# Hymba layer on eight cores: other ring slots for the key and value weights, and a later load of the cached keys and values

## The chip, the cores and the metric

The kernel runs on the 8 cores of one Trainium2 chip, one program on each, with no traffic between cores. The time is device microseconds of the slowest core. TensorE multiplies, VectorE, ScalarE and GpSimd do the elementwise work, and SyncE (SP) issues every DMA.

## The reference

One decoder layer for a prompt of 1024 tokens and 8 samples of 8 new tokens with 1024 cached positions each.

```python
h = _rms_norm(x, attn_norm_g)
z = h @ w_in                                   # 1024 -> q | k | v (512 each) | a | gate (512 each)
q = _rms_norm(q.reshape(N, T, N_HEADS, HEAD_DIM), q_norm_g)
k = _rms_norm(k.reshape(N, T, N_HEADS, HEAD_DIM), k_norm_g)
attn, k_state, v_state = attend(q, k, v)       # dilated windows, 8 heads of 64
u = a * jax.nn.sigmoid(g)
c = _causal_depthwise(concatenate([conv_left, u]), conv_w, conv_b)      # 31 taps
c = jax.nn.silu(_layer_norm(c, conv_ln_g, conv_ln_b))
x = x + concatenate([attn, c]) @ w_out
h = _rms_norm(x, ffn_norm_g)
x = x + (jax.nn.silu(h @ w_gate) * (h @ w_up)) @ w_down                 # 1024 -> 2816 -> 1024
```

The outputs are the new x of both groups, the keys and values (those of the samples behind the copied caches), and the last 30 columns of u.

## The kernel before

Each core owns 128 prompt tokens (every second one of a quarter) and one sample's 8 tokens, 136 columns; for keys and values it also computes the earlier prompt tokens that its queries look at, 712 columns in all, in six tiles (`TILES`, t = 0 to 5). Tile 4 has 72 columns, the others 128. Nothing is exchanged.

**Two parts of each number.** Activations and weights are used as a high part (rounded to float32r) and a low part (the rest), and a product is three matmuls: high by high, high by low, low by high. The weights come as a stream of 94 pieces of 128 x 1024 float32, 512 KB each: 0 to 7 are a and gate of the convolution, 8 to 11 queries, 12 to 15 keys, 16 to 19 values, 20 to 27 the output projection, then the FFN. SP loads piece n into `raw` (6 buffers) once the low part of piece n - 6 has been cut. ScalarE's `high(n)` (L779) copies it, rounding, into a slot of the ring; `low(n)` subtracts that from the raw piece, on VectorE (L1031) or, for the pieces of `LO_POOL` (0, 9, 11, 13, 15, 16, 19 and some later ones), on GpSimd (L393). `high(n)` waits until TensorE has used the piece that had the slot: `w_used` counts the pieces that TensorE has finished, in order.

**The ring.** `ring` has 6 slots and `ring_x` 3 more. `ring_x` lies where `ckT` and `cvv` (the cached keys and values, 1,536 KB each) lie, and these where x's raw copy `xr` was. So the first 26 pieces use 6 slots, piece n in slot n % 6, and slots 6 to 8 join at piece 26, when the sample's attention has used the cache. Key piece 12 has slot 0, and value piece 18 comes next in it; 13 and 19 share slot 1 in the same way.

**The stage of the change.** `keys(t)` and `vals(t)` (L541 to L543, 24 matmuls each) compute one tile against four pieces; all four pieces are used by every tile, so the key pieces come free during `keys(5)` alone. TensorE's order is keys(0) to keys(5) with `turn_keys(t - 2)` (transposes, L562) behind each from t = 2, then vals(0), turn_keys(4), vals(1), turn_keys(5), `ln_sums(2)` (L653, the mean over channels for the convolution's norm), vals(2), the second `ln_sums`, `sample_scores` (L579, needs `ckT`), vals(3), and the attention with further `vals`.

VectorE runs, in one written order, per tile `key_meansq(t)` (L1179, L1183), taps of the convolution (L1123, channels 0 to 255), and `key_norm(t)` (L1189, L1194), which makes `kn`; between them stand the query norm (L1208, L1212), the low parts, and, after the last tap, the channel sums (L1285) that `ln_sums(2)` needs. ScalarE runs `key_squares`, `take_keys` (L889), `key_root` (L884), the products of the taps of channels 256 to 511 (L863, into 12 buffers), and the high parts. GpSimd adds these products up (L412, joins L415), with `low(19)` put in at tap number 49 of its 62. VectorE's channel sums wait for its last join.

SP issues in order: x and pieces 0 to 17, the masks, `ckT` and `cvv` (once x's parts and squares are done), pieces 18 to 21, eight copies of the caches to the outputs (512 KB each), pieces 22 to 25, and so on.

Of the kernel before, what the change touches and what calls it, by code (L numbers as in the profile page):

```python
# [14 lines left out]
KT = D // P  # L15
# [5 lines left out]
CT = DC // P  # L21
TAPS = 31
# [29 lines left out]
NT = len(TILES)  # L52
# [11 lines left out]
N_AG, N_Q, N_K, N_V, N_O = 0, 2 * CT, 2 * CT + NPAIR, 2 * CT + NPAIR + 4, 2 * CT + NPAIR + 8  # L64
# [4 lines left out]
RING, MORE = 6, 3  # L69
N_MORE = N_O + RING  # L70


def ring_slot(n):

    if n < N_MORE:
        return n % RING, n - RING
    return (*range(RING, RING + MORE), *((N_O + i) % RING for i in range(RING)))[(n - N_MORE) % (RING + MORE)], \
        n - RING - MORE


# [7 lines left out]
DVE_CT = 2  # L88
# [7 lines left out]
def layer(nc, w_stream, xT, small_d, mats_d, stT, mask_p, mask_s, kT_c, v_c, cache_k, cache_v,  # L96
          yT_out, ko, vo, uo, so, nk_old, nv_old):
    with ExitStack() as ctx:
# [85 lines left out]
        ckT = place("ckT", [P, NPAIR, CK])  # L184
        cvv = place("cvv", [P, NPAIR, CKT * P])
# [16 lines left out]
        def bank(b, n=512, off=0):  # L202
            return ps[:, b * 512 + off:b * 512 + off + n]

        small_in, mats_in, st_in, mk_in, ck_in, cv_in, y_in = (sem(f"{x}_in") for x in (
            "small", "mats", "state", "masks", "cached_k", "cached_v", "residual"))
        xa_in, xb_in = [sem(f"xa_in{j}") for j in range(4)], [sem(f"xb_in{j}") for j in range(4)]
        raw_in = [sem(f"raw_in{r}") for r in range(RAWS)]
        w_hi, w_lod, w_lop, w_used = sem("w_hi"), sem("w_lo_by_vector"), sem("w_lo_by_pool"), sem("w_used")
# [107 lines left out]
        def _(sp):  # L317
# [9 lines left out]
            def copy_cache(i):  # L327
                rows = slice((i // 2) * 256, (i // 2 + 1) * 256)
                dst, src = ((nk_old, cache_k), (nv_old, cache_v))[i % 2]
                sp.dma_start(dst[rows, :], src[rows, :]).then_inc(s_cp, 16)  # L330
# [18 lines left out]
            sp.dma_start(mkp[:], mask_p).then_inc(mk_in, 16)  # L349
            sp.dma_start(mks[:], mask_s).then_inc(mk_in, 16)  # L350

            sp.wait_ge(xb_lo, KT)
            sp.wait_ge(x_sq, KT)
            sp.dma_start(ckT[:], kT_c.rearrange("a p c -> p a c")).then_inc(ck_in, 16)
            sp.dma_start(cvv[:], v_c.rearrange("a p c -> p a c")).then_inc(cv_in, 16)
            for n in range(18, 22):
                piece(n)
            for i in range(8):
                copy_cache(i)
            for n in range(22, 26):  # L360
                piece(n)

# [23 lines left out]
        def _(pool):  # L386
# [11 lines left out]
            def taps(count, low_at={}):  # L398

                nonlocal taps_done  # L400
                for _ in range(count):
                    i = taps_done
                    if i in low_at:
                        low(low_at[i])
                    c, j, w, src, dst = tap_args(DVE_CT * TAPS + i)
                    if j >= 2:
                        pool.wait_ge(cp_p, i + 1)
                        n = (c - DVE_CT) * (TAPS - 2) + j - 2

                        if j >= 4:  # L410
                            pool.wait_ge(cp_a, n - 1)
                        pool.tensor_tensor(dst, dst, prod[:, i % PRODS, :], ALU.add).then_inc(cp_a, 1)  # L412
                    if j == TAPS - 1:
                        pool.wait_ge(cp_a, n + 1)
                        pool.tensor_tensor(cv[:, c, TS:NTOK], cv[:, c, TS:NTOK], cvo[:, c, :], ALU.add).then_inc(cp_m, 1)  # L415
                    taps_done += 1
# [19 lines left out]
            low(13)  # L436
            low(15)
            low(16)
            taps((CT - DVE_CT) * TAPS, low_at={49: 19})
            for n in (22, 24, 26, 27, 28, 29, 30, 32, 34, 36):  # L440
                low(n)

# [328 lines left out]
        def _(act):  # L771
            def high(n):

                act.wait_ge(raw_in[n % RAWS], 16 * (n // RAWS + 1))
                if N_MORE <= n < N_MORE + MORE:
                    act.wait_ge(d_pv, 1)
                elif n >= RING:
                    act.wait_ge(w_used, ring_slot(n)[1] + 1)
                act.activation(cut_piece(n)[:, 0, :], raw[:, n % RAWS, :], ACT.Copy).then_inc(w_hi, 1)  # L779
# [119 lines left out]
            for t in range(NT):  # L899
                key_squares(t)  # L900
                if t >= 2:
                    take_keys(t - 2)
                if t == NT - 2:
                    high(18)
                    high(19)
                prods(4)
                key_root(t)
                if t == 1:
                    act.wait_ge(q_m, 2)
                    act.activation(qm[:], qm[:], ACT.Sqrt).then_inc(q_rt, 1)  # L910
                prods(7 if t < 3 else 4)
# [93 lines left out]
            for f in range(NF):  # L1005
                i = f % 2
# [20 lines left out]
        def _(dve):  # L1027
# [192 lines left out]
                    dve.tensor_copy(qb[r, :, TS * hh:TS * hh + TS], qT[r, :, 0:TS]).then_inc(q_b, 1)  # L1220

            for t in range(NT):
                if t == NT - 2:
                    low(18)
                key_meansq(t)
                taps(4)
                if t == 0:
                    low(17)
                if t == 0:
                    sample_taps()  # L1230
                key_norm(t)
                if t == 1:
                    query_meansq()
                    taps(11)
                elif t in (2, 3):
                    query_norm(t - 2)
                    taps(2)
                elif t == NT - 2:
                    sample_queries()
                else:  # L1240
                    taps(5)
# [99 lines left out]
            for oc in range(KT):  # L1341
                a, b = halves(e_bank(oc))
# [17 lines left out]
            for f in range(NF):  # L1360
                i = f % 2
# [150 lines left out]
```

## Time and profile before

| | us |
|---|---|
| median of 3 runs (lowest to highest) | 304.81 (304.64 to 305.93) |
| the profiled execution | 304.61 |
| its span, slowest core (core 2) | 302.8 |
| spans of the 8 cores | 301.5 to 302.8 |
| busy: TensorE, VectorE, ScalarE, GpSimd | 283.7, 235.8, 193.4, 124.4 |

By stretches of core 2: VectorE is busy 19.6 to 19.8 of every 20 us from 40 to 100 us, TensorE 16.4 to 17.8 of them; from 120 to 280 us TensorE is busy 19.0 to 20.0 of 20. DMA is nearly silent from 108 to 140 us. A timeline row gives an instruction's start and duration; in brackets stands the idle time ahead of it and what ended it. The matmuls' ends are modelled, so the distance of two starts is the better measure of one. PEclk is the granted clock of TensorE as a share of 2.4 GHz.

### The profile page before, as it was taken

Reading aid. Unit: us, or ns where it says so; the run is one execution under the profiler, and the core shown is the slowest. Engines: PE = TensorE matmul, PEld = TensorE weight load, DVE = VectorE, ACT = ScalarE, POOL = GpSimd, SP = SyncE. Lnnn points to the kernel's source line nnn. Section 1 sums busy time; section 2 is a strip of 40 time slices with the busy share of each in tenths; the row PEclk is TensorE's granted clock in tenths of the full one; section 3 lists DMA queues with packets and bytes.
Section 4 is the critical chain, followed back from the end, with each engine's and each line's share of the span. In section 5 each row is a group of like instructions: output and inputs, shape, how many; then the busy total and the mean of one; then the engine's idle time right before and its main releaser. Section 6 shows DMA issues by size and latency. Waiting matters only on the chain.

```text
span 302.8 us, 5606 instructions; the slowest of 8 cores (301.5 to 302.8 us)
## 1 busy us (share of the span) xinstructions
PE 283.7 (94%) x2068; PEld 257.3 (85%) x2068; DVE 235.8 (78%) x418; ACT 193.4 (64%) x364; POOL 124.4 (41%) x133
## 2 busy tenths in 40 slices
PE   6798995997989699999999998999999999999996
PEld 6698995775756577767889998999999999999996
DVE  1579899999999996343863979999999998674941
ACT  3676958276487554745882596788878876754700
POOL 0307065488395820000545676556655655200000
PEclk9599999799999799999999999999999999999999
DMA  7999966999898400000859996999999999689510
GB/s 149 297 307 302 272 207 189 275 328 246 148 174 222 177 10 0 3 0 0 262 152 96 266 284 191 288 335 333 294 317 291 295 299 281 205 227 308 181 55 18
DMA packets 22619, 62.73 MB, mean 207 GB/s; under 512 B 4152, under 2 KB 9016, under 8 KB 22464
## 3 DMA queue, kind: packets, MB, share of 16 engines
q1 hardware_dynamic: 22592, 62.38, 74.0%
q8 instruction: 16, 0.26, 0.4%
q14 instruction: 11, 0.09, 0.1%
HBM read 61.13 MB, written 5.44 MB: 220 GB/s over the span
## 4 chain that ended last, share of the span: by engine, by line
PE 59%; DVE 24%; DMA 5%; SPq 5%; issue 4%; ACT 3%; DVEq 0%; ACTq 0%
PE ps L471 30%; PE ps L472 11%; DMA raw<-in_w_stream 5%; DVE cv L1123 4%; PE ps L541 4%; PE ps L542 4%; PE ps L543 4%; DVE ring L1031 3%; SPq L325 2%; DVE cvo L1123 2%; PE ps L615 2%; PE ps L648 2%; PE ps L591 2%; DVE x L1036 1%; SPq L322 1%
## 5 line engine op out<-in xcount | busy, mean ns | idle before, releaser
L1031 DVE TENSOR_TENSOR ring<-raw,ring 128x1024 fp32r<-128x1024 f32 x57 | 74.0, 1301 | 10.6 <-ACT ring L779 10.5
L779 ACT ACTIVATE ring<-raw 128x1024 fp32r<-128x1024 f32 x70 | 72.8, 1051 | 14.0 <-DMA raw<-in_w_stream 14.0
L393 POOL TENSOR_TENSOR ring<-raw,ring 128x1024 fp32r<-128x1024 f32 x13 | 33.5, 2588 | 66.6 <-ACT ring L779 66.6
L471 PE MATMUL ps<-h,ring 128*128 128x272 f32 x240 | 58.0, 338 | 1.0 <-DVE gs L1363 1.0
L472 PE MATMUL ps<-h,ring 128*128 128x136 f32 x240 | 54.1, 225 | 0.0
L471 PEld LDWEIGHTS ps<-h,ring 128*128 128x128 f32 x240 | 45.0, 188 | 1.1 <-DVE gs L1363 1.1
L541 PE MATMUL ps<-ring,x 128*128 128x512 f32 (+1 forms) x96 | 40.5, 422 | 5.8 <-DVE ring L1031 3.3
L472 PEld LDWEIGHTS ps<-h,ring 128*128 128x128 f32 x240 | 45.9, 191 | 0.0
L542 PE MATMUL ps<-ring,x 128*128 128x512 f32 (+1 forms) x96 | 39.2, 409 | 0.0
L543 PE MATMUL ps<-ring,x 128*128 128x512 f32 (+1 forms) x96 | 39.0, 406 | 0.0
L453 POOL TENSOR_TENSOR act<-av,act 128x136 fp32r<-128x136 f32 x22 | 21.8, 992 | 18.0 <-ACT act L1003 18.0
L471 PE MATMUL ps<-h,ring_x 128*128 128x272 f32 x112 | 27.7, 338 | 0.6 <-DVE h L1336 0.6
L449 POOL TENSOR_TENSOR s<-sl,r 128x136 f32<-128x136 f32 x22 | 21.9, 994 | 14.8 <-ACT sl L997 14.8
L541 PEld LDWEIGHTS ps<-ring,x 128*128 128x128 f32 (+1 forms) x96 | 17.9, 187 | 11.5 <-DVE ring L1031 4.3
L471 PE MATMUL ps<-act,ring 128*128 128x272 f32 x112 | 26.8, 336 | 0.0
L1031 DVE TENSOR_TENSOR ring_x<-raw,ring_x 128x1024 fp32r<-128x1024 f32 x20 | 25.9, 1302 | 0.4 <-ACT ring_x L779 0.3
L779 ACT ACTIVATE ring_x<-raw 128x1024 fp32r<-128x1024 f32 x24 | 25.0, 1053 | 0.9 <-DMA raw<-in_w_stream 0.9
L472 PE MATMUL ps<-h,ring_x 128*128 128x136 f32 x112 | 25.4, 227 | 0.0
L472 PE MATMUL ps<-act,ring 128*128 128x136 f32 x112 | 25.3, 226 | 0.0
L543 PEld LDWEIGHTS ps<-ring,x 128*128 128x128 f32 (+1 forms) x96 | 18.1, 189 | 5.3
L542 PEld LDWEIGHTS ps<-ring,x 128*128 128x128 f32 (+1 forms) x96 | 18.2, 189 | 4.7
L471 PEld LDWEIGHTS ps<-h,ring_x 128*128 128x128 f32 x112 | 21.0, 188 | 0.9 <-DVE h L1336 0.7
(186 smaller groups left out, 671.9 us busy)
## 6 DMA issues: line engine op xcount, KB each, us to landing
raw<-in_w_stream SPq DMA_DIRECT2D x94, 512.0 KB, 6.8
out_nk_old<-in_cache_k SPq DMA_DIRECT2D x4, 512.0 KB, 26.7
out_nv_old<-in_cache_v SPq DMA_DIRECT2D x4, 512.0 KB, 29.3
xr<-in_xT SPq DMA_DIRECT2D x4, 418.0 KB, 15.0
ckT<-in_kT_c SPq DMA_DIRECT2D x1, 1536.0 KB, 13.9
cvv<-in_v_c SPq DMA_DIRECT2D x1, 1536.0 KB, 18.7
xr<-in_xT SPq DMA_DIRECT2D x4, 294.0 KB, 7.8
y<-in_xT SPq DMA_DIRECT2D x1, 544.0 KB, 7.1
```

The costliest lines, as they stand in the source:

```text
L325: sp.dma_start(xr[:, k:k + n, c0:c1], xT[k:k + n, :, c0:c1].rearrange("k p n -> p k n")).then_inc(done, 16)
L393: pool.tensor_tensor(w[:, 1, :], raw[:, n % RAWS, :], w[:, 0, :].bitcast(F32), ALU.subtract).then_inc(w_lop, 1)
L449: pool.tensor_tensor(s2[:, f % 2, :], sl[:, f % 2, :], r2[:], ALU.mult).then_inc(g_s2, 1)
L453: pool.tensor_tensor(act2[:, f, 1, :], av[:, f % 2, :], act2[:, f, 0, :].bitcast(F32), ALU.subtract).then_inc(g_lo, 1)
L471: pe.matmul(bank(b, N2).rearrange("p (a n) -> p a n", a=2), w_part(n, 0, k), x, start=first, stop=False)
L472: return pe.matmul(bank(b, NTOK), w_part(n, 1, k), x[:, 0], start=False, stop=last)
L541: pe.matmul(out[0:w], h, wh, start=(k == 0), stop=False)
L542: pe.matmul(out[0:w], h, wl, start=False, stop=False)
L543: last = pe.matmul(out[0:w], l, wh, start=False, stop=(k == KT - 1))
L779: act.activation(cut_piece(n)[:, 0, :], raw[:, n % RAWS, :], ACT.Copy).then_inc(w_hi, 1)
L1031: dve.tensor_tensor(w[:, 1, :], raw[:, n % RAWS, :], w[:, 0, :].bitcast(F32), ALU.subtract).then_inc(w_lod, 1)
L1123: dve.scalar_tensor_tensor(out=dst, in0=src, scalar=w, in1=dst, op0=ALU.mult, op1=ALU.add).then_inc(done, 1)
```

## The change

`ring_slot` takes the slots of the first 26 pieces from a table. Key pieces 14 and 15 go to slots 6 and 7 (in `ring_x`, over `xr`), and wait until x's high and low parts and its squares have been made. Value pieces 16 to 19 go to slots 2 to 5, those of pieces 8 to 11, and 20 and 21 to slots 0 and 1, those of 12 and 13. With slots 6 and 7 in use up to the end of `keys(5)`, the loads of `ckT` and `cvv` wait for that (`w_used` at 16) and stand behind the cache copies on SP. `high(18)` and `high(19)` move from tile 4 to tiles 2 and 3 of ScalarE's loop, `low(18)` from ahead of `key_meansq(4)` to ahead of `key_meansq(3)`, and `low(19)` from tap 49 to tap 34 of GpSimd's.

```diff
+EARLY_SLOTS = (*range(RING), *range(RING), 0, 1, RING, RING + 1, 2, 3, 4, 5, 0, 1, 2, 3, 4, 5)
 def ring_slot(n):
     if n < N_MORE:
-        return n % RING, n - RING
-    return (*range(RING, RING + MORE), *((N_O + i) % RING for i in range(RING)))[(n - N_MORE) % (RING + MORE)], \
+        slot = EARLY_SLOTS[n]
+        return slot, max((m for m in range(n) if EARLY_SLOTS[m] == slot), default=-1)
+    return (*range(RING, RING + MORE), *range(RING))[(n - N_MORE) % (RING + MORE)], \
         n - RING - MORE
...
-            sp.wait_ge(xb_lo, KT)
-            sp.wait_ge(x_sq, KT)
-            sp.dma_start(ckT[:], kT_c.rearrange("a p c -> p a c")).then_inc(ck_in, 16)
-            sp.dma_start(cvv[:], v_c.rearrange("a p c -> p a c")).then_inc(cv_in, 16)
             for n in range(18, 22):
                 piece(n)
             for i in range(8):
                 copy_cache(i)
+
+            sp.wait_ge(w_used, N_V)
+            sp.dma_start(ckT[:], kT_c.rearrange("a p c -> p a c")).then_inc(ck_in, 16)
+            sp.dma_start(cvv[:], v_c.rearrange("a p c -> p a c")).then_inc(cv_in, 16)
             for n in range(22, 26):
                 piece(n)
...
-            taps((CT - DVE_CT) * TAPS, low_at={49: 19})
+            taps((CT - DVE_CT) * TAPS, low_at={34: 19})
...
                     act.wait_ge(d_pv, 1)
+                elif n in (N_K + 2, N_K + 3):
+                    act.wait_ge(xa_lo, KT)
+                    act.wait_ge(xb_lo, KT)
+                    act.wait_ge(x_sq, KT)
                 elif n >= RING:
                     act.wait_ge(w_used, ring_slot(n)[1] + 1)
...
                 if t >= 2:
                     take_keys(t - 2)
-                if t == NT - 2:
-                    high(18)
-                    high(19)
+                if t in (2, 3):
+                    high(16 + t)
                 prods(4)
...
             for t in range(NT):
-                if t == NT - 2:
+                if t == NT - 3:
                     low(18)
                 key_meansq(t)
```

VectorE's order between `key_norm(2)` and the mean square of tile 4, before: `low(18)` is the row that writes `ring`, ahead of the reduction over 72 rows (tile 4).

```order
L1194 TENSOR_TENSOR kn<-ps,cols 128x512 [waits k_turned,k_rstd]
L1208 RECIPROCAL qm<-qm 128x272 [waits q_root]
L1212 SCALAR_TENSOR_TENSOR qT<-qr,cols,qm 128x272 [waits q_gain,q_summed,q_rstd]
L1123 SCALAR_TENSOR_TENSOR cvo<-u,small,cvo 128x128 [waits conv_other]
L1123 SCALAR_TENSOR_TENSOR cv<-u,small,cv 128x128 [waits conv_own]
L1031 TENSOR_TENSOR ring<-raw,ring 128x1024 [waits w_hi]
L1179 TENSOR_REDUCE cols<-ksq 72x8 [waits k_squares]
```

The same engine now, between `key_norm(2)` and `key_norm(3)`: the row that writes `ring` stands ahead of tile 3's reduction (128 rows), with the same query norm and two taps ahead of it.

```order
L1201 TENSOR_TENSOR kn<-ps,cols 128x512 [waits k_turned,k_rstd]
L1215 RECIPROCAL qm<-qm 128x272 [waits q_root]
L1219 SCALAR_TENSOR_TENSOR qT<-qr,cols,qm 128x272 [waits q_gain,q_summed,q_rstd]
L1130 SCALAR_TENSOR_TENSOR cvo<-u,small,cvo 128x128 [waits conv_other]
L1130 SCALAR_TENSOR_TENSOR cv<-u,small,cv 128x128 [waits conv_own]
L1038 TENSOR_TENSOR ring<-raw,ring 128x1024 [waits w_hi]
L1186 TENSOR_REDUCE cols<-ksq 128x8 [waits k_squares]
```

So `low(18)` has moved ahead of `kn(3)`, by one tile.

GpSimd's order around `low(19)` before: the row that writes `ring` stands between adds of the last channel group.

```order
L412 TENSOR_TENSOR cv<-cv,prod 128x128 [waits conv_products_added,conv_products]
L412 TENSOR_TENSOR cvo<-cvo,prod 128x128 [waits conv_products_added,conv_products]
L393 TENSOR_TENSOR ring<-raw,ring 128x1024 [waits w_hi]
L412 TENSOR_TENSOR cv<-cv,prod 128x128 [waits conv_products_added,conv_products]
L412 TENSOR_TENSOR cvo<-cvo,prod 128x128 [waits conv_products_added,conv_products]
```

And now: it stands right behind the first join (`cv<-cv,cvo`) and the first add of that group.

```order
L416 TENSOR_TENSOR cv<-cv,prod 128x128 [waits conv_products_added,conv_products]
L419 TENSOR_TENSOR cv<-cv,cvo 128x128 [waits conv_products_added]
L416 TENSOR_TENSOR cv<-cv,prod 128x128 [waits conv_products]
L397 TENSOR_TENSOR ring<-raw,ring 128x1024 [waits w_hi]
L416 TENSOR_TENSOR cvo<-cvo,prod 128x128 [waits conv_products]
```

28 adds and one join stand behind it, where there were 13 adds and the join before.

## Rows read from the trace of the kernel before

**Rows 1.** TensorE, timeline 94 to 119 us: start, duration, instruction, [idle before, releaser].
```profile
94.58 0.66 PE L562 MATMUL ps<-mats,kn 128*128 128x128 f32 x4
...
100.90 0.72 PE L541 MATMUL ps<-ring,x 128*128 128x512 f32 x1 [2.88 <-DVE ring L1031]
...
101.84 0.63 PE L543 MATMUL ps<-ring,x 128*128 128x512 f32 x1
102.27 0.63 PE L541 MATMUL ps<-ring,x 128*128 128x512 f32 x1
...
105.12 0.39 PE L543 MATMUL ps<-ring,x 128*128 128x512 f32 x1
105.36 0.41 PE L562 MATMUL ps<-mats,kn 72*128 72x72 f32 x4
...
111.78 0.38 PE L653 MATMUL ps<-lr,ones_c 128*128 128x136 f32 x1
...
118.04 1.28 PE L579 MATMUL ps<-ckT,qb 128*32 128x512 f32 x12
```

**Rows 2.** VectorE, timeline 87 to 112 us, and one row of 175 us.
```profile
87.39 0.19 DVE L1189 RECIPROCAL cols<-cols 128x8 f32<-128x8 f32 x1
...
90.54 0.55 DVE L1123 SCALAR_TENSOR_TENSOR cvo<-u,small,cvo 128x128 f32<-128x128 f32 x1
...
91.48 0.67 DVE L1179 TENSOR_REDUCE cols<-ksq 128x8 f32<-128x512 f32 x1
...
93.83 0.69 DVE L1194 TENSOR_TENSOR kn<-ps,cols 128x512 f32<-128x512 f32 x1
...
96.99 2.46 DVE L1123 SCALAR_TENSOR_TENSOR cv<-u,small,cv 128x128 f32<-128x128 f32 x1
99.38 1.47 DVE L1031 TENSOR_TENSOR ring<-raw,ring 128x1024 fp32r<-128x1024 f32 x1
...
102.20 0.34 DVE L1123 SCALAR_TENSOR_TENSOR cv<-u,small,cv 128x128 f32<-128x128 f32 x1
...
103.21 0.69 DVE L1194 TENSOR_TENSOR kn<-ps,cols 72x512 f32<-72x512 f32 x1
...
110.56 1.17 DVE L1285 TENSOR_REDUCE lr<-cv 128x136 f32<-128x544 f32 x1
...
175.76 2.32 DVE L1352 TENSOR_REDUCE lr<-ysq 128x136 f32<-128x1088 f32 x1
```

**Rows 3.** ScalarE, timeline 84 to 97 us.
```profile
85.75 0.21 ACT L884 ACTIVATE cols<-cols 128x8 f32<-128x8 f32 x1 [0.36 <-DVE cols L1183]
...
88.40 0.67 ACT L889 ACTIVATE kT<-ps,small 128x512 f32<-128x512 f32 x1
...
94.79 2.00 ACT L779 ACTIVATE ring<-raw 128x1024 fp32r<-128x1024 f32 x2
```

**Rows 4.** GpSimd, timeline 84 to 110 us.
```profile
86.33 0.51 POOL L412 TENSOR_TENSOR cvo<-cvo,prod 128x128 f32<-128x128 f32 x1 [0.23 <-ACT prod L863]
...
96.87 2.44 POOL L393 TENSOR_TENSOR ring<-raw,ring 128x1024 fp32r<-128x1024 f32 x1 [2.03 <-ACT ring L779]
...
107.17 0.46 POOL L415 TENSOR_TENSOR cv<-cv,cvo 128x128 f32<-128x128 f32 x1
```

**Rows 5.** Core 4, TensorE, timeline 94 to 112 us.
```profile
100.20 0.50 PE L541 MATMUL ps<-ring,x 128*128 128x512 f32 x1 [2.54 <-DVE ring L1031]
...
110.98 0.50 PE L653 MATMUL ps<-lr,ones_c 128*128 128x136 f32 x2 [1.19 <-DVE lr L1285]
```

**Rows 6.** Cores 2 and 4: busy time and PEclk, 101 to 105 us.
```profile
core 2: us, PE busy (x) PEld busy (x) DVE busy (x) ACT busy (x) POOL busy (x), PEclk, DMA share, GB/s
101.00:105.00 4.00, 4.00 (x11) 3.14 (x12) 3.87 (x11) 2.95 (x10) 3.13 (x8) 0.57 0.40 142
...
core 4: us, PE busy (x) PEld busy (x) DVE busy (x) ACT busy (x) POOL busy (x), PEclk, DMA share, GB/s
101.00:105.00 4.00, 4.00 (x20) 2.99 (x19) 3.87 (x12) 3.61 (x11) 3.14 (x7) 1.00 0.77 264
```

**Rows 7.** DMA issues: out<-in, count, KB each, us from issue to landing.
```profile
ckT<-in_kT_c SPq DMA_DIRECT2D x1, 1536.0 KB, 13.9
...
raw<-in_w_stream SPq DMA_DIRECT2D x1, 512.0 KB, 35.7
```

## The prediction

> **What bounds the kernel now.** I read three views: TensorE's timeline with its waits, the timelines of the other engines over the same stretch, and then the same place on another core. TensorE's longest wait for a weight piece is 2.88 us, for VectorE's low part, and ends at 100.90 [rows 1]. It sits inside `vals(0)`: after the transposes at 94.58 four of the eight k-steps run, then TensorE stands still until piece 18 has been cut. The piece is cut so late because its slot held key piece 12, which `keys(5)` was still using. ScalarE makes its high part from 94.79 [rows 3], VectorE its low part from 99.38 to 100.85 [rows 2], and GpSimd cuts piece 19 from 96.87 to 99.31 [rows 4].
>
> The wait costs twice. Behind it the matmuls go at 0.43 us each (101.84 to 102.27), at a granted clock of 0.57 over 101 to 105 us on this core [rows 6], the lower of its two levels (1.2 GHz); at 2.4 GHz a step is 0.24 us (105.12 to 105.36) [rows 1]. The low stretch is about 3.5 us, or 8 to 9 matmuls at 0.19 us extra, 1.7 us. So a first reading says 2.9 + 1.7 = 4.6 us are there to be had.
>
> The second reading is what decides. The next thing on TensorE that needs VectorE after `turn_keys(5)` is `ln_sums(2)` at 111.78 [rows 1], and program order puts it ahead of `vals(2)`. It needs the channel sums, which VectorE begins at 110.56 and ends 1.17 us later, at 111.73 [rows 2]. TensorE thus arrives just as they are ready. None of VectorE's rows up to there shows idle time ahead of it [rows 2]: VectorE is what everybody waits for. Core 4 makes the experiment for us: it waited 2.54 us for the same piece, but its clock stayed at 1.00 from 101 to 105, and then it stood 1.19 us at `ln_sums(2)`, waiting for VectorE's sums, until 110.98 [rows 5, 6]. What TensorE wins ahead of that point it hands back there. From 112 us on TensorE is busy nearly without a gap, so what counts is **when `ln_sums(2)` starts**: the later of TensorE's own arrival and VectorE's sums.
>
> **The change part by part.**
>
> *Slots.* Pieces 14 and 15 go to slots 6 and 7, over x's raw copy; 16 to 19 take slots of query pieces 8 to 11; 20 and 21 take those of key pieces 12 and 13. In the trace ScalarE does not wait for a free slot at pieces 14 to 17, and x's low parts and squares, the new conditions of 14 and 15, are finished before either, so nothing moves there: 0 us. The number of cuts is unchanged; only their places differ.
>
> *ScalarE.* `high(18)` moves behind `take_keys(0)`, at about 84, and `high(19)` behind `take_keys(1)`, which began at 88.40. Each is 1.0 us (2.00 for two) [rows 3]. Behind the first stand four products and `key_root(2)`; the root had been done at 85.96 [rows 3] and VectorE asks for it at 87.39 [rows 2], so a delay of up to 1.0 us is covered. The second then ends at about 88.40 + 0.6 (what is passed on) + 0.57 + 1.0 = 90.6. The 2.0 us taken out at 94.79 open slack on ScalarE that nobody waits for. Net on the path: 0.
>
> *GpSimd.* `low(19)` now stands ahead of tap 34, which ran at 86.33 [rows 4]. With products 1 us later it arrives at 86.9 and waits for `high(19)`, until 90.6: 3.7 us of added idle with 28 adds and one join queued behind. It then takes 2.4 us, so the adds resume at 93.1 where they ran from 86.3 before. They need 29 x 0.46 = 13.4 us, to 106.5 at the earliest; before, the last join began at 107.17 [rows 4], paced by ScalarE's products, which come behind `key_root(4)` and keep their place. VectorE asks for that join only at 110.56 [rows 2], 2.9 us after it was done at 107.63. Cost: 0, with that cover.
>
> *VectorE.* The same instructions in another order: `low(18)` moves from before `key_meansq(4)` to before `key_meansq(3)`, at 91.48 [rows 2], and costs 1.2 us there instead of at 99.38. The second thing that moves with it is not in the diff. While GpSimd cut piece 19 from 96.87 on, VectorE's tap at 96.99 took 2.46 us instead of 0.34 (102.20) [rows 2]: 2.1 us lost to GpSimd. With `low(19)` starting at 90.6, that stop falls on the taps behind the query norm (90.54 on [rows 2]) or on `low(18)`. So VectorE's stretch ahead of `kn(3)` grows by 1.2 + 2.1 = 3.3 us, and the stretch behind it shrinks by the same. GpSimd's adds also touch VectorE's taps: 0.55 us beside them, 0.34 without (90.54 and 102.20) [rows 2]. About four slow taps turn fast while GpSimd waits (-0.8), about five fast ones turn slow behind (+1.0): +0.2 us. VectorE's channel sums: 111.73 + 0.2 = 111.9.
>
> *TensorE.* `kn(3)` began at 93.83 [rows 2] and its transposes at 94.58, without a wait [rows 1]. Now it begins at 93.83 + 3.3 = 97.1 and ends at 97.8; `turn_keys(3)` starts at about 97.9, and **a wait of about 3.3 us stands here in place of the 2.9**. `vals(0)` then runs without a stop: 0.4 for the transposes, 24 x 0.235 = 5.6, and 1.7 of low clock, since the wait is at least as long as the one behind which it fell before: 105.6. `turn_keys(4)` needs `kn(4)`, which VectorE finishes at about 104.1 (103.21 + 0.69 + 0.2) [rows 2]. So it starts at 105.5 to 105.8 against 105.36 [rows 1], and `ln_sums(2)` at 111.9 to 112.2 against 111.78. Where the clock stays up it is VectorE's 111.9. **Sum: +0.1 to +0.4 us.** The nearest bounds of the two terms: with no stop of VectorE by GpSimd at all 2.1 us earlier, with it twice 2.1 us later; I take it once, since GpSimd does one such cut here as before.
>
> *The cached keys and values.* Each 1,536 KB load leaves at about 94.5, when `keys(5)` ends, instead of near 48. `sample_scores` wants the keys at 118.04 [rows 1]: 23.5 us later. They landed in 13.9 us before [rows 7], with other transfers ahead; the values are wanted more than 20 us after the keys. Covered, 9.6 us to spare. Pieces 22 to 25 are queued on SP behind this new wait: they leave up to 30 us later than they did, but ScalarE cuts them only after `take_values(5)`, when the values are done, so nobody waits.
>
> **A rule weighed.** GpSimd's cut stopped a VectorE tap, which reads two tensors from SBUF, for 2.1 us; a reduction over one tensor ran beside another such cut at 175.76 in 2.32 us, twice the 1.17 of the half as long one at 110.56 [rows 2], so not slowed. The Trainium skill ("SBUF — State Buffer", section "SBUF: two separate sides") has this as an exclusive lock between VectorE and GpSimd, taken by whoever starts first and held for the whole instruction; the trace agrees. By the row alone the price of the moved cut is 2.1 us again; by the rule it depends on who comes first, which is rival B.
>
> **The rivals.**
>
> *B: `low(18)` gets in first.* If VectorE starts `low(18)` just before GpSimd starts `low(19)`, GpSimd is the one to wait, and its 2.3 us then run beside `key_meansq(3)` (0.9 us, one SBUF operand), so VectorE loses 1.3 instead of 2.1. For it: taps go faster while GpSimd waits, so VectorE may reach `low(18)` at 90.7, within 0.1 us of the tie. Against: at 96.87 GpSimd came while a tap ran and was let in ahead of the next [rows 2, 4]. The sums come 0.7 us earlier: 303.9, still no measurable change.
>
> *C: TensorE's wait is simply gone.* If the stop at `kn(3)` stays under about 1 us and VectorE's sums come earlier too, 2.9 + 1.7 = 4.6 us go: 300.0. For it: the chain of waits runs through this piece. Against: core 4, which had the cheap version of the wait and yet stood at `ln_sums(2)` [rows 5], and VectorE's unbroken work.
>
> *D: GpSimd's adds come late.* If the 3.7 us of waiting are not absorbed by the gaps that its adds had, and adds stretch beside VectorE, the last join comes at 107.6 + 3.7 = 111.3 or later instead of by 110.56, and the sums slip 0.8 to 2 us: 305.4 to 306.6. It decides once the adds resume later than 93.1 + 2.9 = 96.0.
>
> *E: the cached keys come late; slower.* One piece behind the cache copies took 35.7 us to land [rows 7]. If the keys took as long, they would be there at 94.5 + 35.7 = 130.2, and `sample_scores` would hold everything behind it for 12.2 us: 316.8. It decides from a landing over 23.5 us. Against: the copies left near 60 us, and with 3 MB taken out ahead of them they are done before 94.
>
> **How the numbers follow.** The profiled execution took 304.61 us, its span 302.8 and 1.8 around it; the median of the runs shown is 304.81, 0.2 above. 304.61 + 0.4 = **305.0**. Chances: forecast 0.55, B 0.13, C 0.15 (in full or in part), D 0.10 (half of it over the bound), E 0.05, anything else 0.02. A measurement of this kernel tells about 0.5%, 1.5 us, from no change. Faster 0.17, same 0.70, slower 0.13. The range leaves out C and E: 303.3 to 306.6.
>
> **What would show it.** Right: no wait for `ring` in `vals(0)`; a wait of 2.5 to 3.5 us for `kn` near 94.5 to 98; a 2 us stop of VectorE near 90.6 to 93; `ln_sums(2)` within 0.7 us of 111.8; TensorE's time behind it unchanged. Wrong: `ln_sums(2)` before 110.3 (C), a wait there for GpSimd's join (D), a wait for `ckT` (E), or a change of over 1 us in a stretch behind 112 us, where I have nothing moving.

## The result and the profile after

| | before | after |
|---|---|---|
| median (lowest to highest) of 11 runs each, us | 305.12 (304.51 to 306.65) | 306.36 (305.62 to 314.09) |
| ratio, 95% interval | | 1.0047 [1.0024, 1.0070] |
| the profiled execution; its span | 304.61; 302.8 | 307.78; 306.0 |

306.36 us lies inside the range of 303.3 to 306.6, 1.4 above the forecast. The change is no gain but a small loss, 0.2 to 0.7%. A later set of runs gave 1.0028 [1.0006, 1.0050]. Means of core spans, given below with two standard errors, are over cores whose die kept its undisturbed clock.

The cores of the profiled execution: span and mean granted clock.

```profile
core 1: 306.0 us, clock 0.960
...
core 6: 302.2 us, clock 0.972
```

In this execution the cores differ by 3.8 us, where they differed by 1.3 in that of the kernel before, and the metric takes the slowest. TensorE's timeline on that core, 92 to 122 us (the answer to [rows 1]):

```profile
97.93 1.11 PE L566 MATMUL ps<-mats,kn 128*128 128x128 f32 x4 [4.08 <-DVE kn L1201]
98.69 0.78 PE L545 MATMUL ps<-ring,x 128*128 128x512 f32 x1
99.27 0.63 PE L546 MATMUL ps<-ring,x 128*128 128x512 f32 x1
...
103.94 0.39 PE L545 MATMUL ps<-ring,x 128*128 128x512 f32 x1
...
106.73 0.41 PE L566 MATMUL ps<-mats,kn 72*128 72x72 f32 x4
...
113.06 0.40 PE L657 MATMUL ps<-lr,ones_c 128*128 128x136 f32 x2
...
119.21 1.50 PE L583 MATMUL ps<-ckT,qb 128*32 128x512 f32 x16
```

The wait for `ring` inside `vals(0)` is gone. In its place stands a wait of 4.08 us for `kn(3)`, and behind it 12 matmuls 0.43 us apart where 0.23 is the pace from 103.94 on. Nothing waits for `ckT`.

VectorE on the same core (to [rows 2]):

```profile
89.79 0.35 DVE L1130 SCALAR_TENSOR_TENSOR cvo<-u,small,cvo 128x128 f32<-128x128 f32 x1
90.05 2.51 DVE L1130 SCALAR_TENSOR_TENSOR cv<-u,small,cv 128x128 f32<-128x128 f32 x1
92.48 1.48 DVE L1038 TENSOR_TENSOR ring<-raw,ring 128x1024 fp32r<-128x1024 f32 x1
...
94.59 0.53 DVE L1190 TENSOR_SCALAR cols<-cols 128x8 f32<-128x8 f32 x1
95.03 0.62 DVE L1130 SCALAR_TENSOR_TENSOR cvo<-u,small,cvo 128x128 f32<-128x128 f32 x1
...
97.18 0.69 DVE L1201 TENSOR_TENSOR kn<-ps,cols 128x512 f32<-128x512 f32 x1
...
110.51 1.16 DVE L1292 TENSOR_REDUCE lr<-cv 128x136 f32<-128x544 f32 x1
```

GpSimd, 85 to 109 us (to [rows 4]):

```profile
89.91 2.50 POOL L397 TENSOR_TENSOR ring<-raw,ring 128x1024 fp32r<-128x1024 f32 x1 [3.58 <-ACT ring L787]
92.38 0.50 POOL L416 TENSOR_TENSOR cvo<-cvo,prod 128x128 f32<-128x128 f32 x1
...
107.12 0.46 POOL L419 TENSOR_TENSOR cv<-cv,cvo 128x128 f32<-128x128 f32 x1
```

ScalarE's high part of piece 19 (to [rows 3]):

```profile
88.78 1.05 ACT L787 ACTIVATE ring<-raw 128x1024 fp32r<-128x1024 f32 x1
```

The DMA issues of the two cache loads (to [rows 7]): count, KB, us from issue to landing.

```profile
ckT<-in_kT_c SPq DMA_DIRECT2D x1, 1536.0 KB, 6.4
cvv<-in_v_c SPq DMA_DIRECT2D x1, 1536.0 KB, 13.8
```

`high(19)` ends at 89.8, and GpSimd, which had waited 3.58 us for it, cuts piece 19. VectorE's tap beside that takes 2.51 us, then `low(18)` follows, so `kn(3)` starts at 97.18. GpSimd's last join ends at 107.6, 2.9 us before VectorE gets to it.

**One ruler for all kernels.** Cores start the stage at different times, so I measure from the first `turn_keys` transposes, which wait for `kn(0)` (74.57 us on core 1 after, 75.23 on core 2 before). From there VectorE's channel sums start at +35.33 before and +35.94 after on these two cores. Over all eight cores it is 35.2 and 35.9. `ln_sums(2)` starts at +36.3 to 36.6 before. After, it is +37.05 to 37.35 on five cores and +38.49 on three. From `ln_sums(2)` to the end there are 190.9 to 191.7 us on every core of both kernels but core 1 after, with 192.9. So the loss lies where the prediction looked for it, in the time at which `ln_sums(2)` starts.

The clock separates the cores. Windows of cores 1, 3 and 2 of the kernel after (columns as in [rows 6]):

```profile
core 1: us, PE busy (x) PEld busy (x) DVE busy (x) ACT busy (x) POOL busy (x), PEclk, DMA share, GB/s
98.00:102.00 4.00, 4.00 (x12) 3.32 (x13) 3.93 (x7) 0.76 (x4) 3.83 (x9) 0.50 1.02 360
102.00:106.00 4.00, 4.00 (x15) 3.17 (x14) 3.87 (x11) 3.86 (x13) 3.20 (x7) 0.76 0.98 275
...
core 3: us, PE busy (x) PEld busy (x) DVE busy (x) ACT busy (x) POOL busy (x), PEclk, DMA share, GB/s
98.00:102.00 4.00, 4.00 (x15) 3.30 (x14) 3.93 (x8) 0.76 (x4) 3.61 (x8) 0.64 0.95 265
102.00:106.00 4.00, 4.00 (x21) 3.25 (x20) 3.87 (x11) 3.86 (x13) 3.43 (x8) 1.00 0.99 307
...
core 2: us, PE busy (x) PEld busy (x) DVE busy (x) ACT busy (x) POOL busy (x), PEclk, DMA share, GB/s
98.00:102.00 4.00, 4.00 (x20) 3.28 (x19) 3.93 (x8) 0.76 (x4) 3.54 (x8) 1.00 0.98 267
```

Three outcomes stand behind waits of 3.5 to 4.1 us. On cores 0 and 2 the clock stays at 1.00 (2.4 GHz) behind a wait of 3.51 us. On 3, 6 and 7 there is one low stretch, and on 1, 4 and 5 about twice as much. The mean clock over 93 to 106 us is 1.00, 0.87 and 0.74 in these groups. TensorE on core 2:

```profile
111.33 0.50 PE L657 MATMUL ps<-lr,ones_c 128*128 128x136 f32 x2 [1.13 <-DVE lr L1292]
```

It still stands at `ln_sums(2)` for VectorE. One low stretch is swallowed by that slack but for 0.1 to 0.3 us (+37.12 to 37.33 against +37.05); two are not.

The length of the wait may have a part in it. The cores with the wait of 3.51 to 3.56 us are those whose clock had fallen once before, behind the first `turn_keys` (0.81 over 74 to 83 us, where the others have 1.00; 7.6 us to the second one in place of 6.1), so that TensorE came 0.5 us later. In this execution and that of the repeat, six such cores had no low stretch (two) or one (four); the ten cores with a wait of 4.04 to 4.08 us had one (five) or two (five).

### The profile page after: what moved, and what is told of

The parts are those of the page before. It is cut to its first block, busy times and chain, and to the rows that moved or that the text cites. A ratio compares the mean times of both kernels' runs of the same rounds, so it can differ in the third digit from the quotient of the medians.

```text
span 306.0 us, 5607 instructions; the slowest of 8 cores (302.2 to 306.0 us)
## 1 busy us (share of the span) xinstructions
PE 286.9 (94%) x2068; PEld 260.5 (85%) x2068; DVE 235.2 (77%) x418; ACT 194.2 (63%) x364; POOL 123.6 (40%) x133
## 4 chain that ended last, share of the span: by engine, by line
PE 66%; DVE 20%; DMA 6%; issue 3%; POOL 2%; ACT 1%; SPq 1%; DVEq 0%
PE ps L475 30%; PE ps L476 11%; PE ps L545 4%; PE ps L546 4%; PE ps L547 4%; DVE cv L1130 4%; DMA xr<-in_xT 3%; DMA raw<-in_w_stream 3%; PE ps L504 3%; DVE x L1043 2%; DVE ring L1038 2%; PE ps L619 2%; PE ps L652 2%; PE ps L595 2%; DVE cvo L1130 2%
## 5 line engine op out<-in xcount | busy, mean ns | idle before, releaser
L787 ACT ACTIVATE ring<-raw 128x1024 fp32r<-128x1024 f32 x68 | 70.9, 1051 | 12.2 <-DMA raw<-in_w_stream 12.1
L1038 DVE TENSOR_TENSOR ring<-raw,ring 128x1024 fp32r<-128x1024 f32 x56 | 70.6, 1263 | 8.5 <-ACT ring L787 8.5
L397 POOL TENSOR_TENSOR ring<-raw,ring 128x1024 fp32r<-128x1024 f32 x12 | 30.2, 2521 | 69.9 <-ACT ring L787 69.9
L545 PE MATMUL ps<-ring,x 128*128 128x512 f32 (+1 forms) x72 | 31.1, 432 | 1.9 <-DVE ta L1105 1.9
L546 PE MATMUL ps<-ring,x 128*128 128x512 f32 (+1 forms) x72 | 30.1, 418 | 0.0
L547 PE MATMUL ps<-ring,x 128*128 128x512 f32 (+1 forms) x72 | 29.9, 415 | 0.0
L475 PE MATMUL ps<-h,ring_x 128*128 128x272 f32 x112 | 29.2, 351 | 0.5 <-DVE h L1343 0.5
L787 ACT ACTIVATE ring_x<-raw 128x1024 fp32r<-128x1024 f32 x26 | 27.2, 1054 | 1.6 <-DMA raw<-in_w_stream 1.6
L475 PEld LDWEIGHTS ps<-h,ring_x 128*128 128x128 f32 x112 | 22.2, 198 | 0.8 <-DVE h L1343 0.7
L476 PEld LDWEIGHTS ps<-h,ring_x 128*128 128x128 f32 x112 | 22.4, 200 | 0.0
L1043 DVE SCALAR_TENSOR_TENSOR x<-xr,small,x 128x294 fp32r<-128x294 f32 (+1 forms) x16 | 16.3, 1062 | 7.9 <-ACT x L791 6.1
L476 PEld LDWEIGHTS ps<-act,ring 128*128 128x128 f32 x112 | 21.4, 191 | 0.0
```

The costliest lines, as they stand in the source:

```text
L397: pool.tensor_tensor(w[:, 1, :], raw[:, n % RAWS, :], w[:, 0, :].bitcast(F32), ALU.subtract).then_inc(w_lop, 1)
L475: pe.matmul(bank(b, N2).rearrange("p (a n) -> p a n", a=2), w_part(n, 0, k), x, start=first, stop=False)
L476: return pe.matmul(bank(b, NTOK), w_part(n, 1, k), x[:, 0], start=False, stop=last)
L545: pe.matmul(out[0:w], h, wh, start=(k == 0), stop=False)
L546: pe.matmul(out[0:w], h, wl, start=False, stop=False)
L547: last = pe.matmul(out[0:w], l, wh, start=False, stop=(k == KT - 1))
```

## The experiments

My theory after the result was that the slots and the late loads cost nothing. The moved `low(19)` costs VectorE 0.6 to 0.7 us, and the long wait for `kn(3)` costs TensorE's clock the rest, unevenly over the cores. The rival: the clock alone, or VectorE alone, makes the whole loss. All results in one table; "cut beside" is the VectorE instruction that runs while GpSimd cuts piece 19. The last two columns are counted from the first `turn_keys` transposes.

| kernel | ratio to before | mean core span (before beside it) | wait for `kn(3)` | cut beside | sums | `ln_sums(2)` |
|---|---|---|---|---|---|---|
| before | 1 | | none (2.5 to 2.9 for `ring`) | tap | 35.2 | 36.45 |
| a_slots_only | 1.0012 [0.9980, 1.0044] | 301.60 ± 0.15 (301.44) | none (2.6 to 2.9 for `ring`) | tap | 35.2 | 36.4 |
| a_low18_late | 1.0012 [0.9986, 1.0039] | 302.19 ± 0.16 (301.44) | 1.8 to 2.3, then 1.18 for `ring` on six cores | tap | 35.8 | 37.0 |
| a_after_again | 1.0028 [1.0006, 1.0050] | 302.52 ± 0.19 (301.44) | 3.5 to 4.1 | tap | 35.9 | 37.1 to 38.4 |
| b_warm | 1.0016 [0.9998, 1.0035] | 302.13 ± 0.11 (301.51) | up to 0.95, the rest filled | tap | 35.9 | 37.05 |
| a_low19_late | one time, 302.51 us | 300.15 ± 0.18 (301.44) | 0.8 to 1.15 | reciprocal | 33.9 | 35.0 |
| b_low19_late_again | 0.9953 [0.9933, 0.9972] | 300.14 ± 0.12 (301.51) | 0.85 to 1.18 | reciprocal | 33.9 | 35.0 |
| c_tap37 | 0.9959 [0.9946, 0.9973] | 300.08 ± 0.13 (301.47) | 1.8 to 2.2 | reciprocal | 33.7 | 34.9, one core 35.5 |
| b_before_qn | 0.9912 [0.9882, 0.9942] | 298.83 ± 0.15 (301.51) | none | small TENSOR_SCALAR | 32.6 | 33.75 |
| b_after_qn | 0.9894 [0.9862, 0.9926] | 298.52 ± 0.16 (301.51) | 0.87 to 1.16 | tap | 32.3 | 33.5 |
| c_tap37_qn | 0.9945 [0.9925, 0.9965] | 299.43 ± 0.23 (301.47) | 1.8 to 2.2 | reciprocal | 30.9 | 34.0, two cores 35.5 |

The last column minus 36.45 gives the difference of the core spans within 0.3 us in every row (b_before_qn: -2.7 and -2.68; c_tap37_qn, mean of the cores 34.37: -2.1 and -2.04). That is the prediction's second reading, shown: what counts is when `ln_sums(2)` starts.

**The slots and the late loads alone** (edit against the kernel after):

```diff
-            taps((CT - DVE_CT) * TAPS, low_at={34: 19})
+            taps((CT - DVE_CT) * TAPS, low_at={49: 19})
...
-                if t in (2, 3):
-                    high(16 + t)
+                if t == NT - 2:
+                    high(18)
+                    high(19)
...
-                if t == NT - 3:
+                if t == NT - 2:
                     low(18)
```

> The changed kernel's slots and its late load of the cached keys and values, with the cuts of pieces 18 and 19 in their old places on all three engines. Theory 1 (VectorE's order and GpSimd's cut decide, slots and loads cost nothing): TensorE waits 2.9 us in vals(0) again, the channel sums end as in the kernel before, and the time is that of the kernel before, ratio 0.998 to 1.002. Theory 2 (the late loads or the new slots cost time): the ratio is 1.004 or more, with a wait for ckT or a longer stretch behind keys(5).

Measured 1.0012 [0.9980, 1.0044]. TensorE, core 1, stands as long for piece 18 as before, and no wait for `ckT` appears:

```profile
100.14 0.73 PE L545 MATMUL ps<-ring,x 128*128 128x512 f32 x1 [2.88 <-DVE ring L1039]
```

The mean core span is 0.16 ± 0.18 us over the one beside it. So slots and loads cost nothing that the runs can tell, and give nothing by themselves. What the change does to the time is done by where the cuts of 18 and 19 stand.

**`low(19)` back at tap 49, the rest as after:**

```diff
-            taps((CT - DVE_CT) * TAPS, low_at={34: 19})
+            taps((CT - DVE_CT) * TAPS, low_at={49: 19})
```

> The changed kernel with GpSimd's low(19) back at tap 49; all else as changed. Theory 1: GpSimd's cut stops VectorE behind kn(3) again instead of ahead of it, so the wait for kn(3) shrinks from 4.1 to about 2 us, TensorE's clock falls on few cores, ln_sums(2) starts when VectorE's sums are ready on nearly all cores, and the time falls by 0.5 to 1.5 us against the changed kernel, ratio to the kernel before 0.999 to 1.003. Rival (the cut of piece 18 alone makes the wait): the wait stays above 3 us and the ratio at 1.004 or more.

One comparable time came of it, 302.51 us, with a mean core span of 300.15 ± 0.18 against 301.44, so it was repeated:

> The changed kernel with GpSimd's low(19) at tap 49, a second time: its cut ran beside the reciprocal of the query norm and cost VectorE 0.7 us instead of 2.2. Theory 1: mean core span 300.2 again, 1.3 us below the kernel before and 2.3 below the changed one, ratio 0.994 to 0.998.

302.86 us against 304.00, 0.9953 [0.9933, 0.9972]: this one tap number turns the change into a gain. That is more than I had expected of the first of the two runs (0.999 to 1.003, with a wait of about 2 us where it measured 0.8 to 1.15), since I had not seen what the cut would meet. VectorE on core 0 of that first run:

```profile
94.12 1.84 DVE L1215 RECIPROCAL qm<-qm 128x272 f32<-128x272 f32 x1
96.00 1.17 DVE L1219 SCALAR_TENSOR_TENSOR qT<-qr,cols,qm 128x272 f32<-128x272 f32 x1
```

GpSimd there:

```profile
94.48 2.39 POOL L397 TENSOR_TENSOR ring<-raw,ring 128x1024 fp32r<-128x1024 f32 x1
```

The high part is ready early now, so GpSimd cuts as soon as its turn comes, with no wait in brackets, where it had waited for 2.03 us [rows 4]. It meets the reciprocal of the query norm, which keeps its 1.84 us. Only `qT` behind it is stretched, from 0.50 to 1.17. The cut costs VectorE 0.65 us in place of 2.1. The sums come at +33.9 instead of +35.2 although the instructions are the same.

**`low(18)` back ahead of `key_meansq(4)`, `low(19)` early:**

```diff
-                if t == NT - 3:
+                if t == NT - 2:
                     low(18)
```

> The changed kernel with VectorE's low(18) back ahead of the mean square of tile 4; GpSimd's low(19) stays at tap 34. Theory 1: the wait for kn(3) is about 2.8 us (4.1 less 1.2), then TensorE waits a second time in vals(0), for low(18), until about 100; the two waits together are at least as long as the one of 4.1, and the time is 1.003 to 1.008 of the kernel before. Rival (low(18) alone makes the loss): ratio near 1.000.

The ratio of 1.0012 was under the 1.003 to 1.008 that I had expected, and by itself it would speak for the rival. The core spans do not: they are 0.75 ± 0.19 us over the kernel before. TensorE on core 0:

```profile
95.86 0.66 PE L566 MATMUL ps<-mats,kn 128*128 128x128 f32 x4 [1.79 <-DVE kn L1201]
100.49 0.50 PE L545 MATMUL ps<-ring,x 128*128 128x512 f32 x1 [1.18 <-DVE ring L1038]
111.29 0.50 PE L657 MATMUL ps<-lr,ones_c 128*128 128x136 f32 x2 [1.19 <-DVE lr L1292]
```

The wait is split in two, the clock stays at 1.00 on six of the eight cores, and all eight stand at `ln_sums(2)` for VectorE. Its sums are as late as in the kernel after (+35.8 against +35.9). So that lateness comes from the early `low(19)`, not from `low(18)`. The groups of VectorE's instructions from `kn(0)` to the sums show where it sits. Core 2 before (xcount | busy us, mean ns | idle before):

```profile
L1123 DVE SCALAR_TENSOR_TENSOR cv<-u,small,cv 128x128 f32<-128x128 f32 x23 | 12.0, 520 | 0.0
L1123 DVE SCALAR_TENSOR_TENSOR cvo<-u,small,cvo 128x128 f32<-128x128 f32 x21 | 8.8, 420 | 0.0
...
L1183 DVE TENSOR_SCALAR cols<-cols 128x8 f32<-128x8 f32 (+1 forms) x5 | 1.6, 321 | 0.2
```

Core 1 after, over the same stretch:

```profile
L1130 DVE SCALAR_TENSOR_TENSOR cv<-u,small,cv 128x128 f32<-128x128 f32 x23 | 12.2, 529 | 0.0
L1130 DVE SCALAR_TENSOR_TENSOR cvo<-u,small,cvo 128x128 f32<-128x128 f32 x21 | 9.0, 429 | 0.0
...
L1190 DVE TENSOR_SCALAR cols<-cols 128x8 f32<-128x8 f32 (+1 forms) x5 | 1.8, 361 | 0.2
```

20.8 us of taps became 21.2, and the five small TENSOR_SCALARs 0.2 more: +0.6 us. The single stop (2.5 us) is in both. GpSimd, held up for 3.6 us, then adds without a gap from 92.4 to 101.8, and more of VectorE's small instructions run beside its adds. That this is what slows them is argued from where they stand; no run tests it.

**The kernel after once more, beside these:**

> The changed kernel itself, beside the others on one chip: ratio 1.002 to 1.007, a wait of 3.5 to 4.1 us for kn(3) on all cores, and TensorE's clock at its lower level behind it for none, one or two stretches of some 3 us, other cores than in the first profile.

1.0028 [1.0006, 1.0050]; the mean core is 1.1 us over before. Six cores show a clock of 0.87 over 93 to 106 us, two show 0.74. On core 2, one of these two, the sums are ready at 110.8 and TensorE arrives at 112.03, so here the clock sets the time.

**TensorE kept at work during the wait.** The 14 extra matmuls write to a PSUM bank that nobody reads, and change no result:

```diff
+                if t == NT - 1:
+                    pe.wait_ge(q_m, 2)
+                    for _ in range(14):
+                        pe.matmul(bank(3, P), ones_c[:], ones_c[:], start=True, stop=True)
```

> The changed kernel with 14 matmuls of a constant into an unused bank put into TensorE's wait for kn(3) (about 2.9 us of its 3.5 to 4.1 us); they change no result. Theory 1 (what came on top of VectorE's delay was TensorE's clock behind that wait): the clock stays at its upper level from 94 to 106 us on all cores, ln_sums(2) starts 0.1 us behind VectorE's channel sums on all cores, the mean core span falls from 302.5 to about 302.1, and the cores differ less. Rival (the clock costs nothing, since VectorE bounds the stage): the mean core span stays at 302.5.

TensorE, core 0 (the trace records two for each extra matmul):

```profile
94.02 3.29 PE L689 MATMUL ps<-ones_c 128*128 128x128 f32 x28
98.24 0.66 PE L566 MATMUL ps<-mats,kn 128*128 128x128 f32 x4 [0.94 <-DVE kn L1205]
111.94 0.50 PE L657 MATMUL ps<-lr,ones_c 128*128 128x136 f32 x2 [1.12 <-DVE lr L1296]
```

The window of that core (columns as in [rows 6]):

```profile
93.00:106.00 13.00, 12.06 (x72) 10.27 (x71) 12.73 (x26) 7.21 (x22) 12.04 (x26) 1.00 0.73 205
```

The clock is 1.00 on all eight cores, and every one stands 1.1 to 1.3 us at `ln_sums(2)`. With the clock taken out, +0.62 us of core span is left, which is VectorE's part. The kernel after had +1.08, so the clock's part is 0.46 ± 0.25 us on the mean core. The spread (standard deviation) of core spans falls from 0.74 to 0.52. Neither rival holds alone.

**The bound itself: work taken off VectorE ahead of the sums.** The second half of the query norm and the samples' queries go behind the channel sums and the subtraction of the mean that follows them, first in the kernel before:

```diff
-                elif t in (2, 3):
-                    query_norm(t - 2)
+                elif t == 2:
+                    query_norm(0)
+                    taps(2)
+                elif t == 3:
                     taps(2)
                 elif t == NT - 2:
-                    sample_queries()
+                    pass
...
-            low(21)
+            query_norm(1)
+            sample_queries()
             dve.wait_ge(ln_sq, 1)
...
+            low(21)
```

> The kernel before, with the second half of the query norm and the copy of the sample queries (together 3.2 us of VectorE) moved from ahead of the channel sums to behind the centring that follows them. Theory (VectorE's work up to the channel sums bounds this stage, whatever TensorE waits for in it): the sums end about 3 us earlier and the time falls by 2 to 3 us, ratio 0.990 to 0.994. Rival (the wait for piece 18 bounds it): the cut of piece 18 comes earlier too, but the time falls by less than 1 us, since ScalarE's high part of it stays where it was.

301.45 us, 0.9912 [0.9882, 0.9942]. The sums come 2.6 us earlier, and the core spans shrink by 2.68. The wait for `ring` is gone with them, since `low(18)` has less work ahead of it. GpSimd's cut no longer meets a tap. Core 0, GpSimd and then VectorE:

```profile
95.99 2.50 POOL L393 TENSOR_TENSOR ring<-raw,ring 128x1024 fp32r<-128x1024 f32 x1 [2.03 <-ACT ring L779]
```

```profile
96.14 0.68 DVE L1179 TENSOR_REDUCE cols<-ksq 72x8 f32<-72x512 f32 x1
96.85 1.67 DVE L1183 TENSOR_SCALAR cols<-cols 72x8 f32<-72x8 f32 x1
```

The reduction runs beside the cut at its usual 0.67. The TENSOR_SCALAR behind it, which reads one tensor of 72 x 8, takes 1.67 us (1.66 to 1.68 on all eight cores). The same instruction takes 0.23 us on core 1 after (at 101.73) and 0.54 on core 2 before (at 101.48). So one tensor input alone does not keep an instruction clear of the cut.

The same move in the kernel after, with `low(19)` at tap 49:

> The changed kernel with low(19) at tap 49 and the same move of the query norm. Theory: VectorE's work ahead of the sums shrinks by 3.2 us, but GpSimd's cut of piece 19 loses the reciprocal that it ran beside and stops taps for about 2 us again, so the sums come 1.5 to 2 us earlier than with low(19) at tap 49 alone: mean core span about 298.5, ratio 0.988 to 0.992. If the lock were no matter, it would be 297.

TensorE on core 0:

```profile
107.16 0.50 PE L657 MATMUL ps<-lr,ones_c 128*128 128x136 f32 x2 [0.26 <-DVE lr L1294]
```

301.18 us, 0.9894 [0.9862, 0.9926], the fastest kernel run, and ahead of both that the case began with. The reciprocal is no longer there to cover the cut, which stops a tap again:

```profile
94.61 2.49 DVE L1130 SCALAR_TENSOR_TENSOR cv<-u,small,cv 128x128 f32<-128x128 f32 x1
```

At `ln_sums(2)` only 0.26 us are left, so TensorE and VectorE are nearly even. Against the same move in the kernel before it wins 0.3 ± 0.2 us of core span, so the new slots and cuts are worth little more once VectorE is relieved. The comparison is not quite even, as the cut costs VectorE 1.4 us there and 2.1 here.

**The cut of 19 beside the first reciprocal**, by making both high parts one tile earlier:

```diff
-            taps((CT - DVE_CT) * TAPS, low_at={34: 19})
+            taps((CT - DVE_CT) * TAPS, low_at={37: 19})
...
-                if t in (2, 3):
-                    high(16 + t)
+                if t == 1:
+                    high(18)
+                    high(19)
```

> The changed kernel with the high parts of pieces 18 and 19 both at tile 1, where ScalarE idled 4.7 us, and GpSimd's low(19) at tap 37, which falls beside the reciprocal of the first half of the query norm. Theory (the price of GpSimd's cut is set by what VectorE runs beside it: 2.2 us beside taps, 0.5 to 0.7 beside the 1.84 us reciprocal): the sums end 1.5 to 2 us earlier than in the changed kernel, the wait for kn(3) is under 2 us, the mean core span is 300.0 to 300.5, ratio 0.993 to 0.997. Rival (an early cut of piece 19 is bad as such, since it adds to VectorE's stretch ahead of kn(3)): ratio 1.000 or more.

302.96 us, 0.9959 [0.9946, 0.9973]. GpSimd's cut on core 0:

```profile
86.43 2.39 POOL L397 TENSOR_TENSOR ring<-raw,ring 128x1024 fp32r<-128x1024 f32 x1
```

VectorE beside it:

```profile
86.91 1.84 DVE L1216 RECIPROCAL qm<-qm 128x272 f32<-128x272 f32 x1
88.78 0.75 DVE L1220 SCALAR_TENSOR_TENSOR qT<-qr,cols,qm 128x272 f32<-128x272 f32 x1
```

The place is early, as in the kernel after, and the price is still small: 0.25 us. An early cut is not dear in itself; a cut beside a tap is.

And both together:

> The same with the second half of the query norm and the sample queries moved behind the channel sums as before. Theory: GpSimd's cut keeps its reciprocal, so the 1.8 us that the cut cost when that move was made with tap 49 are won too on VectorE; but TensorE arrived only 0.3 us ahead of the sums there, so it takes the bound and no more than 0.3 to 1 us comes through: mean core span 297.7 to 298.3 (298.5 with tap 49), ratio 0.986 to 0.990.

This missed its 297.7 to 298.3 us: 302.70 us, and mean core spans of 299.43 ± 0.23. The sums did come at +30.9, 1.4 us ahead of b_after_qn's. But VectorE, core 0, then waits for TensorE:

```profile
104.49 1.18 DVE L1295 TENSOR_REDUCE lr<-cv 128x136 f32<-128x544 f32 x1
...
107.99 0.72 DVE L1298 TENSOR_TENSOR cv<-cv,ps 128x544 f32<-128x544 f32 x1 [1.19 <-PE ps L657]
```

The bound had crossed over to TensorE. Now `kn(3)`, which comes 0.9 us later than in b_after_qn, counts: `ln_sums(2)` stands at +34.0 against +33.5. On cores 4 and 6 the clock falls to 0.87, which makes it +35.5. Where TensorE waits for VectorE at `ln_sums(2)`, that wait takes up all or part of such a stretch; here nothing did. An estimate that moves one engine by more than the other's distance (0.26 us in b_after_qn) has to be made anew for the other.

## Why the prediction was right, and where it was not

**The number.** 306.36 us is in the range, and in part by luck. The sum was to be +0.1 to +0.4 us; the ratio makes it +1.4, and the mean core span +1.1 in the repeat. The range reached as far as 306.6 because of rival D, which did not come. Three of the signs named for a wrong or a right forecast speak against it on core 1: the wait was over 3.5 us, `ln_sums(2)` stood at 113.06 and not within 0.7 of 111.8, and the stretch behind it changed by over 1 us.

**The bound.** Right, and shown in the table of the runs: the start of `ln_sums(2)`, set by VectorE's sums at a core whose clock stays up, moves the mean core span one for one, within 0.3 us.

**Slots and cached loads: 0.** Right (a_slots_only). The keys landed in 6.4 us where 9.6 us were spare on top of 13.9.

**ScalarE: 0, `high(19)` ending at 90.6.** Right. It ended at 89.8, and `turn_keys(2)` waited 0.8 us as before.

**GpSimd: wait of 3.7 us, last join covered by 2.9.** Right: 3.58, and 2.9 us between the join's end and VectorE's need.

**VectorE's stop moves to the taps ahead of `low(18)`.** Right: 2.51 us at 90.05. So rival B's tie went the other way: GpSimd's cut came first. The rule from the Trainium skill ("SBUF — State Buffer", section "SBUF: two separate sides") has the price depend on the instruction that the cut meets. The runs bear it out, with 2.1 us beside a tap, 1.4 where it met the TENSOR_SCALAR, 0.65 and 0.25 us where it met the reciprocal. I used it for rival B alone, and did not ask what it would make of `low(19)` at its old tap.

**Channel sums +0.2 us.** This term was mis-sized: it measured +0.6 to +0.7. I counted four taps turned fast and five turned slow. In fact GpSimd's backlog ran on without a gap for 9.4 us, taps took 0.4 us more in sum, and the small TENSOR_SCALARs, which I had left out, another 0.2 (0.23 us before at 92.19, 0.53 now at 94.59). The same effect put four slow taps ahead of `kn(3)`.

**A wait of about 3.3 us.** It was 3.5 to 4.1. VectorE's stretch ahead of `kn(3)` grew by 4.0 us by the ruler (+18.60 to +22.61), not 3.3. The four slow taps are 0.7 of it and the TENSOR_SCALAR 0.3. `low(18)` took 1.4 us to the next start and not 1.2. Such a cut takes 1.2 where GpSimd has finished its adds (at 111.6), and the row of 1.47 at 99.38 had shown the other price.

**1.7 us of low clock behind it, `ln_sums(2)` at 111.9 to 112.2.** This is the term that took the time past the forecast. I carried one low stretch over from the wait of before. The measured cores have none, one, or two: 12 matmuls at 0.2 us extra and slow transposes before them. From `turn_keys(3)` to `turn_keys(4)` it is 8.80 us on core 1 and 6.09 on core 2, so 2.7 us. By the ruler of the result section, `ln_sums(2)` was to come 0.1 to 0.4 us later. It came 0.6 later with no stretch, up to 0.9 with one, and 2.0 with two. And I reckoned for one core, where the metric takes the slowest of eight. In the profiled execution that was a core with two stretches. In the repeat's it was not: core 3 (303.8 us) had one stretch and came to the first `turn_keys` 1.4 us later than core 2 (303.0 us), which had two.

**Unchanged behind 112 us.** Right on seven cores. On core 1 the stretch was 1.9 us longer. It stood 1.41 us for `gs` (the FFN's gate part) at 187.36 where other cores stood 1.0 to 1.2, and its clock was 0.77 over 186 to 192. A wait there is in the kernel before too. The repeat's cores did not show it (190.9 to 191.6 us behind `ln_sums(2)`). It accounts for the 1.4 us by which the profiled execution stands above the median. It is not peculiar to the change: core 6 of b_before_qn stood 2.33 us for `gs`, had a clock of 0.83 over 180 to 200, and took 195.4 us behind `ln_sums(2)` where the others took 191.0 to 191.1. Why the wait grows on single cores stays open.

**The rivals.** C (the wait simply gone, 300.0) did not come, for the reason given against it. D and E did not come: the adds resumed at 92.4, under the 96.0 from which D decides, and the keys were there long before 118 us.

## What to carry to other kernels

When a wait is moved rather than removed, ask what the other engine does until the next point at which they meet; only that point's time is worth anything, and the slack there says how much of a low clock it can swallow. A long GpSimd instruction is worth placing by the VectorE instruction that it meets, as read from a trace: beside the reciprocal in place of a tap, it turned a loss of 0.3 to 0.5% into a gain of 0.5%. One tensor input is no rule for it, as the TENSOR_SCALAR shows. And a wait of 4 us has a second price in TensorE's clock, which differs from core to core of one execution.

## What the runs showed of the hardware that was not expected

- The same 2.4 us cut on GpSimd cost VectorE 2.1 us beside a two-input tap, and 0.25 to 0.65 us where it began beside a reciprocal of 128 x 272. The reciprocal kept its 1.84 us in both cases. A TENSOR_SCALAR of 72 x 8 with one tensor input did not: 1.67 us in place of 0.23 to 0.54.
- Among GpSimd's short adds VectorE's small instructions take longer too: a tap 0.55 or 0.62 us for 0.35, and a TENSOR_SCALAR of 8 columns up to 0.53 for 0.23, though not each time (0.23 at 92.51 on core 0 of c_tap37, between two adds).
- Behind waits of 3.5 to 4.1 us, cores of one execution had a granted clock of 1.00, 0.87 or 0.74 over the same 13 us. Behind the waits of 2.5 to 2.9 us of the kernel before, six of eight cores had one low stretch and two none. Waits of 2.2 to 2.3 us left it at 1.00 on most cores, though not on all (core 2 of c_tap37, cores 4 and 6 of c_tap37_qn, cores 1 and 6 of a_low18_late: 0.87).
- Matmuls on constants in the gap held it at 1.00 on all eight cores over 93 to 106 us.
